# Three moves around the depthwise convolution: a table load, two gated tiles, and running sums in PSUM

## The diff under test

Sigmoid's table is loaded by name before the wait for the first a tile, and the copy of the modulation rows (`ada.copy`) comes one job later, behind the first gate tile. Gated tiles 2 and 3 are formed after tap 15 of tile 1 and no longer between tiles 1 and 2. For tile 2 both running sums lie in one PSUM bank, that of u tile 2, after that tile was copied out; the last even and the last odd tap write to SBUF as before.

```diff
@@ scalar(act), the loop over jobs
             if t == "a" and u == 0:
                 norms_of(1)
-            if (t, u) == (("w1", 1) if last else ("gt", 0)):
+                act.preload_act_table_set("sigmoid_and_others")
+            if (t, u) == (("w1", 1) if last else ("a", 1)):
                 ada.copy(act)
@@ class OddMixer
     MEAN, VAR, POOL, CONV = 4, 5, 6, 7
+    TAPS = 2
@@ mix(dve, after_first), conv(k)
             dve.wait_ge(self.s_glu, k + 1)
             if k:
                 dve.wait_ge(self.s_cv, k)
+            even, odd = cv[:, k, :], self.half[:, :]
+            if k == 2:
+                dve.wait_ge(self.s_ev, self.number["u", 2] + 1)
+                even, odd = PS[:, self.TAPS, 0:W], PS[:, self.TAPS, HALF // 2:HALF // 2 + W]
             for t in range(CWID):
-                src, to = GL[:, k, t:t + W], self.half[:, :] if t % 2 else cv[:, k, :]
+                src, sums = GL[:, k, t:t + W], odd if t % 2 else even
+                to = sums if t < CWID - 2 else self.half[:, :] if t % 2 else cv[:, k, :]
                 if t == 0:
                     m = dve.tensor_scalar(to, src, self.tap(t, k), vec(core, "conv_b", k, k + 1), ALU.mult, ALU.add)
                 elif t == 1:
                     m = dve.tensor_scalar(to, src, self.tap(t, k), None, ALU.mult)
                 else:
                     dve.wait_ge(self.s_tap, k * CWID + t - 1)
-                    m = dve.scalar_tensor_tensor(out=to, in0=src, scalar=self.tap(t, k), in1=to, op0=ALU.mult, op1=ALU.add)
+                    m = dve.scalar_tensor_tensor(out=to, in0=src, scalar=self.tap(t, k), in1=sums, op0=ALU.mult, op1=ALU.add)
                 m.then_inc(self.s_tap, 1)
+                if (k, t) == (1, CWID // 2):
+                    glu(2)
+                    glu(3)
@@ mix(dve, after_first), the order of the work
-        for k in range(self.ON_DVE - 1):
-            glu(k)
-            conv(k)
-            if k == 0:
-                after_first()
-        for k in range(self.ON_DVE - 1, HT):
-            glu(k)
-        conv(self.ON_DVE - 1)
+        glu(0)
+        conv(0)
+        after_first()
+        glu(1)
+        conv(1)
+        conv(2)
```

## What the kernel has to compute

```python
def odd_mixer(h, w_in, w_out, pool_w, pool_scale, conv_w, conv_b, ln_g, ln_b,
              pool_hist, conv_hist, q_start):
    proj = h @ w_in
    u, a, gt = jnp.split(proj, [MIX_HALF, MIX_HALF + CONV_CH], axis=-1)
    ...
    pooled = (jnp.concatenate(pooled, axis=-1) - u.astype(F32)).reshape(B, T, POOL_GROUPS, POOL_GC)
    pool_out = jnp.einsum('btgc,gcd->btgd', pooled, pool_w.astype(F32)).reshape(B, T, MIX_HALF)
    pool_out = pool_out * pool_scale.astype(F32)
    glu = a * jax.nn.sigmoid(gt)
    glu_ext = jnp.concatenate([conv_hist.astype(glu.dtype), glu], axis=1)
    cv = lax.conv_general_dilated(glu_ext.astype(F32), conv_w.astype(F32)[:, None, :],
                                  window_strides=(1,), padding='VALID',
                                  dimension_numbers=('NWC', 'WIO', 'NWC'),
                                  feature_group_count=CONV_CH) + conv_b.astype(F32)
    mu = jnp.mean(cv, axis=-1, keepdims=True)
    var = jnp.mean(jnp.square(cv - mu), axis=-1, keepdims=True)
    cv = (cv - mu) * lax.rsqrt(var + EPS) * ln_g.astype(F32) + ln_b.astype(F32)
    conv_out = jax.nn.silu(cv)
    out = jnp.concatenate([pool_out.astype(h.dtype), conv_out.astype(h.dtype)], axis=-1) @ w_out
```

## Baseline

| | us |
|---|---|
| time before, median of 3 runs (lowest to highest) | 812.67 (812.54 to 813.57) |
| time of the profiled execution | 813.08 |
| span of the profiled execution, slowest core (all cores) | 811.3 (803.7 to 811.3) |
| VectorE, tile 0: start of the first tap, start of the last tap | 624.41, 633.37 |
| VectorE, tile 1: start of the first tap, start of the last tap | 635.02, 643.98 |
| VectorE, tile 2: start of the first tap, start of the last tap | 645.82, 658.20 |
| gated tiles 2 and 3, start of the first operation to end of the last | 644.82 to 645.89 |
| end of the copy of u tile 0, u tile 2, u tile 3 out of PSUM | 638.84, 643.36, 645.62 |
| VectorE's first read of the column sums (L2032) | 659.87 |
| TensorE waits for a DMA after 657 us | none |

### Profiler output for the unedited kernel

One profiled execution on the slowest core, in us unless ns is written; L12 is line 12 of the kernel. 1 busy time (PEld: TensorE's weight loads), 2 busy tenths in 40 slices (PEclk: granted clock), 3 DMA queues, 4 the chain that ended last, 5 costly groups with the idle time before them and its releaser, 6 DMA issues. The chain is left out here.

```text
span 811.3 us, 11107 instructions; the slowest of 8 cores (803.7 to 811.3 us)
## 1 busy us (share of the span) xinstructions
PE 758.1 (93%) x4652; PEld 570.1 (70%) x4652; DVE 279.1 (34%) x666; ACT 218.9 (27%) x493; POOL 33.2 (4%) x48
## 2 busy tenths in 40 slices
PE   3489999999999999899998999999998989999996
PEld 2076456665335544444586899999997988999995
DVE  2167602430000456357454721111116967111001
ACT  3046311210002544455443432210004244111111
POOL 0000000000004001100000000000000430000000
PEclk9689999999999999999999999999999999999999
DMA  8999467615668601202112998566655376999730
GB/s 261 336 296 340 153 264 272 233 40 195 221 255 279 206 0 32 73 0 105 61 57 104 300 336 313 210 226 250 248 209 208 112 210 224 327 343 349 280 137 29
DMA packets 19346, 164.23 MB, mean 202 GB/s; under 512 B 5592, under 2 KB 7384, under 8 KB 9952
## 3 DMA queue, kind: packets, MB, share of 16 engines
q1 hardware_dynamic: 17008, 158.88, 55.5%
q0 software_dynamic: 1280, 4.20, 1.7%
q10 hardware_dynamic: 1008, 0.44, 0.2%
HBM read 161.69 MB, written 1.82 MB: 202 GB/s over the span
## 5 line engine op out<-in xcount | busy, mean ns | idle before, releaser
L586 PE MATMUL PS<-weights,even_h_old 128*128 128x512 f32 x288 | 130.5, 599 | 0.8 <-ACT even_i_old L1076 0.8
L1626 PE MATMUL PS<-trunks_hidden,weights 128*128 128x166 f32 (+1 forms) x768 | 99.4, 291 | 0.0
L1626 PEld LDWEIGHTS PS<-trunks_hidden,weights 128*128 128x128 f32 x768 | 99.0, 190 | 0.0
L586 PEld LDWEIGHTS PS<-weights,even_h_old 128*128 128x128 f32 x288 | 53.1, 190 | 63.7 <-issue 60.9
L1626 PE MATMUL PS<-trunks_h,weights 128*128 128x166 f32 (+1 forms) x736 | 97.2, 293 | 0.0
L1626 PEld LDWEIGHTS PS<-trunks_h,weights 128*128 128x128 f32 x736 | 96.2, 190 | 0.0
L238 PE MATMUL PS<-weights,c_silu 128*24 128x512 f32 x352 | 46.2, 647 | 11.4 <-DMA weights<-in_ada 11.4
L1788 DVE TENSOR_TENSOR trunks_hidden<-trunks_hidden 128x166 f32<-128x166 f32 (+1 forms) x64 | 20.0, 316 | 105.9 <-ACT trunks_hidden L1690 105.9
L588 PE MATMUL PS<-even_h_new,weights 128*128 128x264 f32 (+1 forms) x256 | 51.6, 361 | 3.0 <-ACT even_h_new L939 2.1
L588 PEld LDWEIGHTS PS<-even_h_new,weights 128*128 128x128 f32 x256 | 44.1, 198 | 11.9 <-issue 6.7
L1690 ACT ACTIVATE trunks_hidden<-PS 128x166 f32<-128x166 f32 (+1 forms) x64 | 18.8, 298 | 97.3 <-PE PS L1626 90.5
(11 more groups left out here) (305 smaller groups left out, 899.9 us busy)
## 6 DMA issues: line engine op xcount, KB each, us to landing
weights<-in_w SPq DMA_DIRECT2D x24, 2048.0 KB, 9.5
weights<-in_ada SPq DMA_DIRECT2D x22, 2048.0 KB, 9.1
weights<-in_even_in SPq DMA_DIRECT2D x9, 2048.0 KB, 12.2
trunks_weights_more<-in_w SPq DMA_DIRECT2D x8, 2048.0 KB, 8.5
weights<-in_even_out SPq DMA_DIRECT2D x2, 2048.0 KB, 8.4
trunks_weights_more<-in_ada SPq DMA_DIRECT2D x2, 2048.0 KB, 14.5
weights<-in_odd_in SPq DMA_DIRECT2D x2, 2048.0 KB, 8.1
weights<-in_odd_out SPq DMA_DIRECT2D x2, 2048.0 KB, 10.7
```

Of the source, the lines that this page charges most:

```text
L586: m = pe.matmul(bank, a(k), w[:, k * HALF:(k + 1) * HALF], start=(k == 0), stop=(k == KT - 1))
L1626: m = pe.matmul(PS[:, n % BANKS, 0:N], a, b, start=(k == 0), stop=(k == len(pairs) - 1))
```

## Timing with the edit

Change in run time: -0.27%.

Over 15 runs of each kernel the time after is 0.9973 of the time before, with a 95% interval of 0.9962 to 0.9985: 0.27% less, that is 2.2 us of 812.67 (1.2 to 3.1 us). Executions in which the cores of one die ran at a lower clock than the others are left out of the ratio.

The account below looks back on a forecast made before the run. VectorE's three convolutions set the end before; afterwards GpSimd's pooled tiles would, with the column sums read at 657.9 instead of 659.87 us. So 812.67 - 2.0 = 810.6 us, range 809.4 to 812.1.

Parts of the forecast that it names:

- the table load and the row copy hide: ScalarE ahead of the first gated tile: 1.28 us load and 0.59 us copy leave the path, -1.9 us for tiles 0 and 1.
- VectorE and GpSimd hold each other up, and PSUM sums end it: Taps of tile 2 beside GpSimd's windows: reading one SBUF tensor keeps 0.30 to 0.36 us each; tile 2 had taken 12.38.
- The rival: Tile 2: PSUM taps take 0.47 us or more, last addition 659.2 or later, kernel 813 us; no chance of its own.
- The sum for VectorE's end: VectorE's last addition of tile 2: ends near 654 to 656 us instead of 658.9.
- the step that GpSimd would bind: Pooling products wait for GpSimd, ending near 656.0 instead of 657.13; column sums read about 657.9 instead of 659.87, gain 2.0 us.
- The price of the step itself: From GpSimd's end to VectorE's read of the column sums: 0.5 us of products and 1.2 us of column sums.
- the best case: TensorE's own work up to the column sums' read allows 657.3 us at best, a gain of at most 2.6 us.
- The sum for it: TensorE from 645.06: tile 3 9.0 us, pooling products 1.8, column sums 1.2, allowing 657.3 us at best.

## Afterwards

### Why the prediction was right, and which step failed

Positions below are counted from ScalarE's copy of the first a tile out of PSUM; the stretch runs from there to VectorE's first read of the column sums, the TensorE products that add up the channels of the four convolved tiles.

**What the change did.** The main cause of the gain is that VectorE's chain of three convolutions no longer ends last: its last addition moved from 37.6 to 34.2 us, and TensorE, which had waited 0.54 us for it ahead of the column sums, now runs without a wait; the sums are read 3.1 us earlier. Two of the three parts carry this. Loading the table and copying the rows elsewhere, alone, took 1.8 us off the stretch. The running sums in PSUM alone took 1.2 us off, and the same 1.2 us on top of the other two. Moving gated tiles 2 and 3 into tile 1 adds next to nothing: without it the stretch is 35.50 us, with it 35.45, and alone it made the stretch 1.0 us longer, 0.3 us by VectorE's later end and 0.6 us by column sums at a granted clock of 0.50 instead of 1.00. What ends last after the change is TensorE's own unbroken stream: with 1.15 us of its work left out the read came 0.3 us earlier, and then TensorE waited for VectorE again.

**Right: the table load and the row copy hide.** The prediction took both off the path, as ScalarE was idle ahead of them. Forecast -1.9 us for the first gated tile; it moved by 1.8 us, from 2.53 to 0.7 us. Nothing gave it back later: with this part alone the next layer's first table load came at 43.25 us instead of 45.07 (core 5). The two moves were not run apart; the load took 1.28 us and the copy 0.59.

**Right: VectorE and GpSimd hold each other up, and PSUM sums end it.** Each tap of tile 2 read two tensors of SBUF beside GpSimd's pooling windows; with its sum in PSUM it reads one. Forecast 0.30 to 0.36 us for each tap; measured 0.30. Tile 2 took 12.4 us from first to last tap with sums in SBUF beside GpSimd, and 9.0 with sums in PSUM beside the same GpSimd operations. The Trainium skill, page "SBUF — State Buffer", section "Who interferes with whom", has it that a Vector instruction with two SBUF inputs contends with a GpSimd instruction that reads SBUF, and one with at most one SBUF input, outside the modes that use two ports, does not. This case's traces agree: from start to start 0.30 us for every tap that adds to a sum in PSUM, up to 0.6 us for a tap with its sum in SBUF. The rival, that taps with their sums in PSUM take 0.47 us or more, falls. The sum for VectorE's end counted one tap too many (31 steps and then the last tap again), so 0.30 us a tap meant 653.6 us and not 654. It ended at 655.5 in the positions of the kernel before, inside the forecast 654 to 656 partly by luck: tile 2 began 1.8 us later than forecast, for the reason that follows.

**Wrong: the step that GpSimd would bind.** The prediction said that GpSimd "starts about 0.9 us earlier" (GpSimd's first operation had stood until VectorE's tile 1 ended, and the prediction kept this) and ends near 656.0, so that the column sums are read at 657.9 and only 2.0 us are won. In positions from the copy that is an end of 34.7 us; it ended at 30.4. With the table part and the gated tiles in, its first operation went through at once, at 17.7 us, instead of standing until tile 1 ended. The taps behind it, still with their sums in SBUF, cost VectorE 1.4 us in tile 1, and the first tap of tile 2 came at 24.4 us instead of the forecast 22.6. I had moved the gated tiles only as 1.0 us of VectorE work and had not asked what they do to GpSimd. The price of the step itself was right where GpSimd did end last: with the PSUM sums alone the read came 1.94 us behind GpSimd's end, and the prediction had 1.9. With GpSimd out of the way the bound was TensorE, which the prediction had named as the best case, 2.6 us; it gave 3.1. The sum for it was 0.35 us too long. Counted from start to start, tile 3 took 8.74 us (9.0 in the sum), the pooling products 1.70 (1.8), the column sums 1.38 (1.2), and the read came 0.03 us behind them (0.2): 11.85 us instead of 12.2. The other 0.15 us is that tile 3 starts at 23.6 us instead of the 23.75 I had taken.

**The size.** Forecast 2.0 us, measured 2.2 (1.2 to 3.1) on the whole time. In the stretch the traces show 2.9 us up to the next layer, and all of it reaches the end of the core (144.9 us from there, before and after). The measured interval holds 2.9 us as well as 2.0, so the whole times alone could not have shown the failed step. That 2.0 came so near to 2.2 is in part luck, as the step that cut the forecast from 2.6 to 2.0 us did not happen.

### What to carry to other kernels

When VectorE and GpSimd work side by side in SBUF and one of them is on the path, put a running sum that VectorE reads and writes many times into a free PSUM bank: here 31 taps beside GpSimd went from 12.4 to 9.0 us, and without GpSimd beside them the taps in SBUF had taken 8.96. Before moving work that only shortens an engine off the path, ask whether it turns several short waits of TensorE into one long one: the gated tiles alone did, the granted clock fell behind the long wait, and 0.6 of the 1.0 us by which the stretch grew lay in the column sums at that clock. A table load that stands between two operations of the path belongs into the idle time ahead of them; look for the last function of the old set, and load behind it.

### What the runs showed of the hardware

- GpSimd's wait for VectorE was not limited to one instruction. With VectorE's taps, each with two SBUF tensors, following each other at 0.30 us, the first window operation stood 5.72 us, over 17 taps, and the taps were not slowed at all. The Trainium skill, page "SBUF — State Buffer", says in its section "SBUF: two separate sides" that whichever starts first gets the ports for the whole instruction; here the engine that had them kept them over a whole row of instructions, and the measurement decides. Once GpSimd was in, the two took turns: the taps took 0.38 to 0.66 us, and GpSimd's windows were little slower than beside taps with their sums in PSUM (the last two operations of a tile 0.71 us against 0.57). A tap that reads one tensor of SBUF could be slower too: the first tap of tile 2 in the kernel before took 0.56 us, against 0.37 in tiles 0 and 1, and no run tells why. What lets GpSimd in is not settled. In the kernel before, with the table part alone and with the PSUM sums alone it got in when tile 1 ended. In the kernel after it got in at once, 0.1 us behind the last gated tile. With the gated tiles alone it got in with them, and was shut out again for 4.74 us behind its third operation.
- With the gated tiles moved alone, TensorE's granted clock fell to 0.50 behind one wait of 1.9 us that followed short pooling products (core 3), and the last four instructions of the column sums took 1.36 to 1.48 us on all eight cores, against 0.83. In the kernel before, whose waits in this part were 0.9, 1.0 and 0.5 us, the slow column sums (1.27 to 1.48 us) came on four of the eight cores, though up to there the engines stood at the same positions on all eight, within 0.05 us. In the kernel after, without these waits, on none; and on none with the table part alone (waits of 0.3 to 0.5 us), the PSUM sums alone (0.9 and 0.6 us) or all but the PSUM sums (1.0 us). So longer waits go with the fall, but they do not decide it by themselves, and no run here separates them from what else differs. On those four cores the change gained 4.3 to 4.7 us up to the next layer instead of 2.9; they were not the slowest in the profiled execution, so its time doesn't show it.
